# Routing from eight scores a half, two value pieces beside the heads, and expert rows spread anew, in a two-layer decoder trunk

## The chip, the cores and the metric

The kernel runs on one core of a Trainium2 chip. The core has five engines with a queue each: TensorE (PE in the rows, with its weight loads as PEld), VectorE (DVE), ScalarE (ACT), GpSimd (POOL) and SyncE (SP), and 16 DMA engines. The metric is the device time of one execution in microseconds, the median of three runs.

## The reference

Two layers work on 512 tokens of 2048 features in float32. Layer 0 mixes tokens with a gated DeltaNet, layer 1 with stick-breaking attention; beside either stands a cross-attention into 256 memory tokens. Each layer ends with a PEER layer, in which every token picks 32 single-neuron experts out of 16384. Cut to what matters here:

```python
p = x @ gdn_w_in[li]                                 # (or sb_w_in): q, k, v, z, b, a, qm
mix = gated_deltanet(q, k, v, z, b, a, ...)          # layer 0; stick_breaking(q, k, v) in layer 1
mem_o = memory_attention(qm, mem, mem_w_kv[i])
y = jnp.concatenate([mix, mem_o], -1) @ w_out[i]
x = layer_norm(DN_ALPHA * x + y, ...)
x = layer_norm(DN_ALPHA * x + peer(x, ...), ...)

def peer(x, w_q, sub_keys, u_tab, v_tab):            # 4 heads, 2 halves of 128 scores each
    s = einsum('thpc,pnc->thpn', qry, sub_keys)
    sv, si = lax.top_k(s, 16)
    cand = sv[:, :, 0, :, None] + sv[:, :, 1, None, :]     # 16 x 16 pair sums a head
    cv, ci = lax.top_k(cand, 8)
    expert = i1 * 128 + i2                                  # of the 8 best pairs
    out = (gelu(x . u_tab[expert]) * softmax(cv)) @ v_tab[expert]
```

In the DeltaNet q, k and v first pass a causal convolution over 4 tokens and a silu. Each head solves a triangular system of 64 tokens a chunk, with keys scaled by beta and by decays, and then runs a scan over chunks. The eight largest pair sums always lie among the pairs of the eight largest scores of each half, since a score with eight greater ones in its half has eight greater sums.

## The kernel before

**Units and stages.** The work is cut into four units, a layer times a half of 256 tokens: u0 and u1 are layer 0, u2 and u3 layer 1. A unit passes through the same stages. *proj*: eight weight pieces of 256 columns (`by_feature`, L752); in layer 0 ScalarE copies each out, VectorE convolves it (L1619 to L1627) and ScalarE applies silu. *mix*: the heads. *memory*: the cross-attention. *out*: eight pieces of the output projection. *back*: layer norm, queries (L1137) and scores (L1149) of the first tile of 128 tokens, its routing on VectorE, then the same of the second tile; meanwhile TensorE turns the next unit's input (L772, L785). The loops are written out in Python, so the program is one straight order on each engine.

**The heads of layer 0.** They go in four pairs (`delta_heads`). TensorE turns keys and values (`ktok` L873, `vtok` L877); VectorE scales the turned keys by beta and decay (Kp, L1672) and by the rest of the decay (Kd, L1676), ScalarE scales the values (L1361) and takes the exponential of the decays (L1367). Then five levels follow, in which TensorE, ScalarE and VectorE alternate (L928, L1237, L1716), building the inverse. Between the steps TensorE runs *fills* (L825): matmuls of pieces that depend on nothing in the heads (z and qm, and in u0 the memory's keys and values). A table, `TARGETS`, says how many fill matmuls stand at each of the 60 beats: (pieces - 1) x 32 / 60, so 4.8 in u0 with ten pieces and 2.7 in u1 with six.

**Weights.** All pieces come over SyncE's queue into two buffers in turn (2 MB each, L560 on), so a piece is asked for when TensorE has left the piece two before it.

**Expert rows.** The experts of unit u-1 are worked off during unit u, those of u3 in a tail behind everything. A unit has 64 slots of 128 experts each (a slot holds one expert for every token of a tile). For each, GpSimd gathers 1 MB of u_tab and 1 MB of v_tab by indirect DMA (L700) into rings of three buffers, VectorE makes a *dot row* (L1978) and a *value row* (L2016, `VR = VR * coef + ...`); in the tail TensorE sums most values (L1184).

**What sets their order.** Where a row stands in VectorE's stream is written ahead: `plan` numbers TensorE's groups, and `STEPS_AT` gives each group the count of rows that must stand before VectorE's work on it. The count grows with the group's weight (`WEIGHTS`, or `cost`), scaled so that a unit's stages share the rows as `ROWS_IN` says, and the last step before the unit's first scores is `HELD_FROM`:

```python
scale = (rows_by[HELD_FROM[u]] - rows_by[BEGUN]) / sum(ROWS_IN[u].values())
...
so_far += ROWS_IN[u][a] * WEIGHT[n] / weights[a]
```

`routing` is a generator of steps; `queries` takes them `PARTS` at a time and puts rows between them.

Of the kernel before, what the change touches and what calls it, by code (L numbers as in the profile page):

```python
# [11 lines left out]
P = 128  # L12
CHUNK = 64
SUB = 4
# [4 lines left out]
HALF_TOPK = 16  # L19
# [10 lines left out]
def build(nc, x, x_turned, mem_turned, gdn_chunks, sb_chunks, kv_chunks, out_chunks, query_chunks, small, norms_in, wide_norms,  # L30
# [23 lines left out]
    NQRY = 2 * PH * P // WCOLS  # L54
    NKV = 2 * MH * P // WCOLS
# [50 lines left out]
    for u, (l, f) in enumerate(UNITS):  # L106
# [3 lines left out]
        FILLS.append(z[:2] + kv + z[2:3] + qm + z[3:] if l % 2 == 0 else v + qm)  # L110
# [51 lines left out]
    for u, (l, f) in enumerate(UNITS):  # L162
# [156 lines left out]
    with ExitStack() as ctx:  # L319
# [27 lines left out]
        convout = R[:, 6160:7184].rearrange("p (r b t) -> p r b t", r=2, b=2)  # L347
        sbkT = R[:, 3072:7168].rearrange("p (h t) -> p h t", t=S)
# [51 lines left out]
        iota16 = sb("iota16", [P, 16])  # L400
# [159 lines left out]
        def _(sp):  # L560
            def weights(*name):
# [11 lines left out]
                elif what in ("proj", "v", "z", "qm"):  # L573
                    w += {"proj": 0, "v": 8, "z": 8, "qm": 12}[what]
# [80 lines left out]
        def _(pool):  # L655
# [30 lines left out]
            link(pool.iota(iota16[:, :], [[1, 16]], base=0, channel_multiplier=0, allow_small_or_imprecise_dtypes=True))  # L686
# [41 lines left out]
        def _(pe):  # L728
# [61 lines left out]
            def project(u):  # L790
# [8 lines left out]
                for w in range(NFIRST):  # L799
                    by_feature(group("proj", u, w), weights("proj", u, w), xT, KT)  # L800
# [411 lines left out]
        def _(act):  # L1212
# [58 lines left out]
            def project(u):  # L1271
# [873 lines left out]
```

## Time and profile before

| | us |
|---|---|
| median of 3 runs (2692.55, 2693.1, 2702.75) | 2693.1 |
| the profiled execution, its own time | 2701.22 |
| its span in the trace | 2699.2 |
| TensorE busy | 2279.0 (84%) |
| VectorE busy | 1667.2 (62%) |
| GpSimd busy | 765.6 (28%) |
| ScalarE busy | 569.0 (21%) |
| granted TensorE clock, mean | 0.927 |

The span runs from the first to the last instruction; the execution's own time has 2 us around it. Busy shares are means over stages that differ much, so the table is only a first look. DMA moved 809.81 MB, 536.90 of them through the indirect gathers. Where each stage begins and ends was taken from TensorE's groups: mix is 146.9 to 390.3 in u0, 723.5 to 1002.1 in u1, 1412.5 to 1555.6 in u2 and 1931.3 to 2091.6 in u3; u1's projection starts at 594.0; the tail starts at 2300.1.

### The profile page before, as it was taken

To read this page: it belongs to the slowest core of one execution; us is meant where nothing else is said; L and a number is where in the kernel's file an instruction comes from. 1 tells how busy PE (TensorE), PEld (TensorE's weight loads), DVE (VectorE), ACT (ScalarE), POOL (GpSimd) and SP (SyncE) were. 2 spreads that over 40 slices of the span, in tenths; PEclk is the share of its full clock that TensorE was granted. 3 is DMA by queue.
4 is the path that set the end of the run, shared out by engine and by line. 5 is a ranking of instruction groups with operands and counts; after the bars stand their busy time and mean duration, and the time that the engine had idled before them with its cause. 6 is when DMAs were issued, how large, how long until landed. Compare 5 with 4: busy or idle time off the path is not lost. (4 is left out here: it accounts for less than half of the span.)

```text
span 2699.2 us, 28428 instructions
## 1 busy us (share of the span) xinstructions
PE 2279.0 (84%) x11428; PEld 1891.1 (70%) x11428; DVE 1667.2 (62%) x2369; ACT 569.0 (21%) x1056; POOL 765.6 (28%) x553
## 2 busy tenths in 40 slices
PE   7999998999878878899999749959999788077675
PEld 6888887898767667788788637858888678032222
DVE  1233331257788884678657767787677777874554
ACT  1332221122422222031104310320343111010100
POOL 1000000002333231422233433213344332454452
PEclk9999999999988878899999869979999889589998
DMA  4431124467977775988899989879999998989997
GB/s 179 149 117 63 65 84 177 174 234 287 367 281 281 269 269 199 421 322 342 341 412 379 401 336 407 335 284 368 386 391 370 360 403 330 355 353 423 376 423 286
DMA packets 95905, 809.81 MB, mean 300 GB/s; under 512 B 10592, under 2 KB 10656, under 8 KB 12064
## 3 DMA queue, kind: packets, MB, share of 16 engines
q0 software_dynamic: 73728, 536.90, 50.2%
q1 hardware_dynamic: 22048, 271.11, 25.3%
q8 instruction: 91, 1.49, 0.2%
q14 instruction: 38, 0.31, 0.0%
HBM read 799.58 MB, written 8.39 MB: 299 GB/s over the span
## 5 line engine op out<-in xcount | busy, mean ns | idle before, releaser
L1978 DVE CUSTOM_DVE_ANT_0 UR<-UR,X 128x2048 f32<-128x2048 f32 x256 | 588.2, 2298 | 209.1 <-DMA UR<-in_peer_u,idx 201.9
L700 POOL DMA_INDIRECT VR<-in_peer_v,idx x253 | 385.0, 1522 | 1086.8 <-DVE VR L2016 908.3
L700 POOL DMA_INDIRECT UR<-in_peer_u,idx x256 | 364.7, 1425 | 807.1 <-DVE idx L1963 571.5
L2016 DVE SCALAR_TENSOR_TENSOR VR<-VR,coef 128x2048 f32<-128x2048 f32 x186 | 437.1, 2350 | 106.4 <-DMA VR<-in_peer_v,idx 103.5
L1184 PE MATMUL acc<-VR,diag 128*128 128x512 f32 x472 | 230.8, 638 | 146.8 <-DMA VR<-in_peer_v,idx 69.7
L1184 PEld LDWEIGHTS acc<-VR,diag 128*128 128x128 f32 x472 | 92.0, 204 | 285.0 <-issue 166.5
L825 PE MATMUL acc<-XT,W 128*128 128x256 f32 x1024 | 268.4, 409 | 0.0
L760 PE MATMUL banks<-W,MIX 128*128 128x256 f32 x1032 | 236.1, 391 | 21.9 <-DMA W<-in_out_chunks 15.4
L752 PE MATMUL banks<-XT,W 128*128 128x256 f32 x1152 | 252.7, 381 | 0.0
L752 PEld LDWEIGHTS banks<-XT,W 128*128 128x128 f32 x1152 | 219.5, 191 | 32.9 <-issue 3.2
L760 PEld LDWEIGHTS banks<-W,MIX 128*128 128x128 f32 x1032 | 202.1, 197 | 55.3 <-issue 26.5
L825 PEld LDWEIGHTS acc<-XT,W 128*128 128x128 f32 x1024 | 199.0, 203 | 35.7 <-issue 8.5
L752 PE MATMUL acc<-XT,W 128*128 128x256 f32 x896 | 200.8, 386 | 7.5 <-ACT XT L1258 7.5
L752 PEld LDWEIGHTS acc<-XT,W 128*128 128x128 f32 x896 | 173.2, 194 | 34.3 <-issue 10.2
L1137 PE MATMUL banks<-XT,W 128*128 128x128 f32 x1344 | 160.2, 282 | 14.8 <-DMA W<-in_query_chunks 12.2
L1137 PEld LDWEIGHTS banks<-XT,W 128*128 128x128 f32 x1344 | 157.7, 198 | 17.2 <-issue 16.3
L760 PE MATMUL acc<-W,MIX 128*128 128x256 f32 x504 | 115.9, 392 | 11.5 <-DMA W<-in_out_chunks 6.8
L760 PEld LDWEIGHTS acc<-W,MIX 128*128 128x128 f32 x504 | 99.0, 197 | 27.8 <-issue 13.6
L823 PE MATMUL acc<-W,XT 128*128 128x256 f32 x512 | 114.3, 380 | 0.0
L823 PEld LDWEIGHTS acc<-W,XT 128*128 128x128 f32 x512 | 96.8, 191 | 12.9
L1237 ACT ACTIVATE MIX<-banks 128x256 f32<-128x256 f32 x95 | 36.4, 383 | 279.1 <-PE banks L928 128.9
L1137 PE MATMUL acc<-XT,W 128*128 128x128 f32 x704 | 82.2, 278 | 6.6 <-DMA W<-in_query_chunks 6.1
(353 smaller groups left out, 2692.6 us busy)
## 6 DMA issues: line engine op xcount, KB each, us to landing
W<-in_gdn_chunks SPq DMA_DIRECT2D x28, 2048.0 KB, 8.5
W<-in_sb_chunks SPq DMA_DIRECT2D x28, 2048.0 KB, 11.8
W<-in_out_chunks SPq DMA_DIRECT2D x32, 1536.0 KB, 10.3
W<-in_query_chunks SPq DMA_DIRECT2D x24, 2048.0 KB, 9.0
W<-in_kv_chunks SPq DMA_DIRECT2D x8, 2048.0 KB, 8.5
X<-in_x SPq DMA_DIRECT2D x3, 2048.0 KB, 9.6
R<-in_wide_norms SPq DMA_DIRECT2D x4, 1024.0 KB, 8.8
UR<-in_peer_u,idx POOLq DMA_INDIRECT x256, 10.8
```

The source lines that it names most:

```text
L700: pool.indirect_dma_start(ring[:, n % RING, :], None, rows, bass.IndirectOffsetOnAxis(idx[:, u % 2, t, s:s + 1], 0)).then_inc(landed[n % R ...
L752: last = pe.matmul(sub(ps, 2)[:, b, :], w[:, k, b * P:b * P + P], src[:, k, :], start=(k == 0), stop=(k == kt - 1))
L760: last = pe.matmul(sub(ps, 2)[:, i, :], src[:, k, t * P:t * P + P], w[:, k, :], start=(k == 0), stop=(k == kt - 1))
L823: last = pe.matmul(ps, a[:, k, cols], w[:, k, :], start=(k == 0), stop=(k == KT - 1))
L825: last = pe.matmul(ps, w[:, k, cols], a[:, k, :], start=(k == 0), stop=(k == KT - 1))
L1137: last = pe.matmul(ps[:, b, :], a[:, k, b * P:b * P + P], xT[:, k, t * P:t * P + P], start=(k == 0), stop=(k == KT - 1))
L1184: last = pe.matmul(acc[:, c, :], a, ring[:, n % RING, 512 * c:512 * c + 512], start=first, stop=final)
L1237: read(act.activation(dst, src, func, scale=scale), *name)
L1978: dve.tensor_tensor_reduce(a, a, X[:, TU * UNITS[u][1] + k // SLOTS, :], 1.0, 0.0, ALU.mult, ALU.add, hdot[:, gi, k % GROUP:k % GROUP + 1] ...
L2016: dve.scalar_tensor_tensor(out=a, in0=a, scalar=c, in1=VR[:, m % RING, :], op0=ALU.mult, op1=ALU.add).then_inc(v_freed[m % RING], 1)
```

## The change

Four edits are made together.

1. *Routing.* A half's scores give their first eight alone; `match_replace` and the second round of maxima and indices go. The pairs are 8 x 8 instead of 16 x 16, and the tables that turn a pair's place into indices shrink with them.
2. *Scaled keys.* Kp and Kd are made by ScalarE, between its `seg` and `vtok` steps.
3. *Value pieces.* In u1 the last two projection pieces (values of the last four heads) are no longer in the projection but among the fills, which are eight now (3.7 matmuls a beat). VectorE convolves them in the second level of head pairs 1 and 2, and ScalarE's silu stands in the fourth level.
4. *Rows.* `ROWS_IN`, one number of `HELD_FROM` and the weights of the first projection pieces change.

```diff
+    FIRST_OF = (NFIRST, NFIRST - 2, NFIRST, NFIRST)
-    ROWS_IN = ({}, {"proj": 20, "mix": 60, "memory": 5, "out": 22, "back": 5},
-               {"proj": 26, "mix": 50, "memory": 6, "out": 24, "back": 6},
-               {"proj": 22, "mix": 47, "memory": 6, "out": 23, "back": 5})
-    HELD_FROM = (0, 130, 130, 118)
+    ROWS_IN = ({}, {"proj": 19, "mix": 56, "memory": 5, "out": 25, "back": 7},
+               {"proj": 32, "mix": 47, "memory": 5, "out": 23, "back": 5},
+               {"proj": 27, "mix": 51, "memory": 6, "out": 23, "back": 5})
+    HELD_FROM = (0, 130, 130, 124)
...
+        late = [("late", u, w) for w in range(FIRST_OF[u], NFIRST)]
+        if late:
+            FILLS.append([z[0], late[0], z[1], late[1], z[2]] + qm + z[3:])
...
-            load("proj", u, w)
-            plan("proj", u, w, cost=0.0 if w < 2 and u != 2 else 1.0)
+            if w < FIRST_OF[u]:
+                load("proj", u, w)
+                plan("proj", u, w)
...
+                experts_full(act, "ktok", u, j)
+                ps = sub(bank("ktok", u, j))
+                for i in range(SUB):
+                    h, t = 2 * j + i // 2, i % 2
+                    ins = act.activation(sub(Kp_of[f])[:, i, :], ps[:, t, :], ACT.Copy, scale=bexpg[:, t, h:h + 1])
...
+                    ins = act.activation(sub(Kd_of[f][j % 2])[:, i, :], ps[:, t, :], ACT.Copy, scale=eg[:, t, H + h:H + h + 1])
...
+                    if n == 3 and FIRST_OF[u] <= 5 + j < NFIRST:
+                        late_silu(u, 5 + j)
...
+            def late_conv(u, w):
+
+                fill_was_read(dve, "late", u, w)
+                link(dve.tensor_copy(convlate[:, :, 0:3], hist[:, 2 * w:2 * w + 2, :]))
+                convolve(w, convlate, vT[:, 2 * w - 8:2 * w - 6, :])
...
+                    if n == 1 and FIRST_OF[u] <= 5 + j < NFIRST:
+                        late_conv(u, 5 + j)
...
-            PARTS = 11
+            PARTS = 8
...
-                    ins = dve.max(tv[:, b, 0:8], s_sb[t][:, b, :])
...
-                        dve.max_index(ti[:, b, 0:8], tv[:, b, 0:8], s_sb[t][:, b, :])
-                        ins = dve.match_replace(s_wk[:, b, :], tv[:, b, 0:8], s_sb[t][:, b, :], -3.0e38)
...
-                    ins = dve.max(tv[:, b, 8:16], s_wk[:, b, :])
...
+                    ins = dve.max(tv[:, b, :], s_sb[t][:, b, :])
...
-                    ins = dve.max_index(ti[:, b, 8:16], tv[:, b, 8:16], s_wk[:, b, :])
+                    ins = dve.max_index(ti[:, b, :], tv[:, b, :], s_sb[t][:, b, :])
...
-                c4 = [P, PH, HALF_TOPK, HALF_TOPK]
+                c4 = [P, PH, TOPK, TOPK]
...
-                h3 = [P, SLOTS, HALF_TOPK]
+                h3 = [P, SLOTS, TOPK]
```

The effect of the fourth edit, counted in VectorE's order: dot and value rows together that stand ahead of a place, from the first row of u0's experts on (128 a unit).

| ahead of | before | now |
|---|---|---|
| u1's mixer | 28 | 27 |
| u1's memory attention | 88 | 83 |
| u1's first routing call | 121 | 121 |
| u2's memory attention | 212 | 215 |
| u2's first routing call | 249 | 249 |
| u3's memory attention | 332 | 339 |
| u3's first routing call | 366 | 372 |
| u3's second routing call | 392 | 392 |

Three places in the engines' orders follow. First VectorE in u2's first routing call, before: MIX holds the values and indices, R the scores, and the L2016 rows are value rows of u1's experts.

```order
L1916 MAX_INDEX MIX<-MIX,R 128x8
L1917 MATCH_REPLACE R<-MIX,R 128x128
L1921 MAX MIX<-R 128x8 x8
L2016 SCALAR_TENSOR_TENSOR VR<-VR,coef 128x2048
L1925 MAX_INDEX MIX<-MIX,R 128x8 x8
L2016 SCALAR_TENSOR_TENSOR VR<-VR,coef 128x2048
L1928 CAST MIX<-MIX 128x128
L1932 TENSOR_TENSOR MIX<-MIX 128x1024
L1936 MAX MIX<-MIX 128x8 x4
L1939 MAX_INDEX MIX<-MIX 128x8 x4
```

The same place after the change (value rows are L2039 there):

```order
L1944 MAX MIX<-R 128x8 x8
L1948 MAX_INDEX MIX<-MIX,R 128x8 x8
L2039 SCALAR_TENSOR_TENSOR VR<-VR,coef 128x2048
L1951 CAST MIX<-MIX 128x64
L1955 TENSOR_TENSOR MIX<-MIX 128x256
L2039 SCALAR_TENSOR_TENSOR VR<-VR,coef 128x2048
L1959 MAX MIX<-MIX 128x8 x4
L1962 MAX_INDEX MIX<-MIX 128x8 x4
```

Between the maxima and the pair sums one set of index searches is left, and the value rows stand closer together in the call.

Second, TensorE at the end of u1's projection and the start of its first head pair, before: a piece is 32 matmuls of L752 from the turned input XT (two blocks of 128 columns by 16 blocks of features; the trace records each as two), L849 sums squares, L854 turns the gates, L825 is a fill.

```order
L752 MATMUL banks<-XT,W 128x256 x32
L849 MATMUL banks<-MIX,ones 128x512
L854 MATMUL acc<-ident,bg 16x128 x2
L752 MATMUL acc<-XT,W 128x256 x32
L873 MATMUL banks<-ident,R 128x128 x2
L877 MATMUL banks<-ident,R 128x128 x4
L825 MATMUL acc<-XT,W 128x256 x2
L885 MATMUL banks<-R,ident 128x256 x4
L825 MATMUL acc<-XT,W 128x256 x3
```

And after:

```order
L757 MATMUL acc<-XT,W 128x256 x32
L855 MATMUL acc<-MIX,ones 128x512
L757 MATMUL banks<-XT,W 128x256 x32
L855 MATMUL banks<-MIX,ones 128x512 x2
L860 MATMUL banks<-ident,bg 16x128 x2
L879 MATMUL acc<-ident,R 128x128 x2
L883 MATMUL acc<-ident,R 128x128 x4
L831 MATMUL acc<-XT,W 128x256 x3
L891 MATMUL banks<-R,ident 128x256 x4
L831 MATMUL acc<-XT,W 128x256 x4
```

No piece stands between the last sums of squares any more, and the fills between the head's steps are three and four matmuls instead of two and three.

Third, ScalarE in a first head pair of layer 0, before: L1355 makes `seg`, L1361 scales the values, L1367 is the exponential of the decays with its table load, L1372 copies a turned block.

```order
L1355 ACTIVATE MIX<-tri_gt,g 128x128 x4
L1361 ACTIVATE X<-acc,bg 128x128 x4
L1367 ACT_TABLE_LOAD
L1367 ACTIVATE MIX<-banks 128x512
L1372 ACTIVATE R<-acc 128x2x256
```

And after:

```order
L1365 ACTIVATE MIX<-tri_gt,g 128x128 x4
L1372 ACTIVATE X<-banks,bexpg 128x128 x4
L1376 ACTIVATE X<-banks,eg 128x128 x4
L1381 ACTIVATE X<-acc,bg 128x128 x4
L1387 ACT_TABLE_LOAD
L1387 ACTIVATE MIX<-banks 128x512
L1392 ACTIVATE R<-acc 128x2x256
```

The eight scalings of the keys stand ahead of the exponential.

## Rows read from the trace of the kernel before

**Rows 1.** Stretches by stage: window, length, engines' busy us, PEclk, DMA share, GB/s.
```profile
core 0: us, PE busy (x) PEld busy (x) DVE busy (x) ACT busy (x) POOL busy (x), PEclk, DMA share, GB/s
146.90:390.30 243.40, 243.05 (x1439) 213.45 (x1438) 87.51 (x175) 64.78 (x142) 0.00 (x0) 0.99 0.22 79
594.00:723.50 129.50, 128.24 (x604) 112.51 (x605) 100.39 (x210) 39.82 (x52) 39.08 (x26) 0.96 0.81 317
723.50:1002.10 278.60, 219.41 (x1184) 185.61 (x1183) 239.14 (x280) 70.20 (x145) 90.47 (x63) 0.86 0.73 276
1049.60:1154.60 105.00, 91.89 (x384) 78.18 (x384) 63.20 (x61) 7.62 (x11) 39.59 (x22) 0.90 0.90 373
1154.60:1286.70 132.10, 126.28 (x864) 118.40 (x864) 106.88 (x240) 30.97 (x67) 28.54 (x26) 0.99 0.86 332
1286.70:1412.50 125.80, 120.90 (x544) 103.70 (x544) 71.72 (x54) 10.27 (x21) 39.59 (x27) 0.99 0.92 375
1412.50:1555.60 143.10, 123.41 (x592) 108.44 (x592) 105.86 (x79) 54.59 (x71) 58.49 (x41) 0.93 0.95 385
1700.50:1807.90 107.40, 75.58 (x609) 73.96 (x608) 81.53 (x163) 32.94 (x71) 19.83 (x16) 0.87 0.79 310
1807.90:1931.30 123.40, 120.90 (x544) 103.71 (x544) 88.84 (x129) 7.80 (x16) 46.05 (x29) 0.99 0.92 368
1931.30:2091.60 160.30, 159.55 (x801) 142.24 (x802) 113.84 (x88) 70.77 (x87) 73.66 (x45) 1.00 0.94 373
2216.60:2300.10 83.50, 71.22 (x576) 69.89 (x576) 63.06 (x121) 21.01 (x51) 17.43 (x12) 0.92 0.84 328
2362.00:2690.00 328.00, 234.46 (x480) 93.43 (x480) 179.50 (x213) 36.29 (x81) 154.17 (x114) 0.93 0.93 379
```

**Rows 2.** Waits in u1's mixer: who waits for whom, us, times, longest.
```profile
PE banks L928 <- DVE R L1716: 19.7, 10, 4.2
...
PEld banks L905 <- DVE X L1676: 8.4, 1, 8.4
```

**Rows 3.** VectorE's groups in u1's mixer: shapes, count, busy us, mean ns, idle before.
```profile
L1978 DVE CUSTOM_DVE_ANT_0 UR<-UR,X 128x2048 f32<-128x2048 f32 x32 | 73.6, 2299 | 2.3 <-DMA UR<-in_peer_u,idx 1.2
L2016 DVE SCALAR_TENSOR_TENSOR VR<-VR,coef 128x2048 f32<-128x2048 f32 x31 | 72.9, 2351 | 1.4 <-DMA VR<-in_peer_v,idx 0.5
```

**Rows 4.** Stretches of first routing calls in u0, u2 and u3.
```profile
558.30:578.80 20.50, 19.63 (x176) 19.46 (x175) 19.81 (x93) 1.00 (x3) 0.35 (x1) 1.00 0.57 206
1747.00:1792.50 45.50, 29.23 (x244) 28.55 (x242) 36.31 (x100) 5.42 (x9) 9.99 (x9) 0.90 0.90 347
2262.10:2305.70 43.60, 31.92 (x266) 31.25 (x264) 42.69 (x108) 4.34 (x9) 6.36 (x7) 0.96 0.84 323
```

**Rows 5.** VectorE's groups in u0's first routing call.
```profile
L1917 DVE MATCH_REPLACE8 R<-MIX,R 128x128 f32<-128x128 f32 x8 | 2.2, 275 | 0.0
L1925 DVE FIND_INDEX8 MIX<-MIX,R 128x8 uint32<-128x128 f32 x8 | 2.1, 286 | 0.0
L1921 DVE MAX8 MIX<-R 128x8 f32<-128x128 f32 x8 | 1.6, 278 | 0.0
...
L1936 DVE MAX8 MIX<-MIX 128x8 f32<-128x256 f32 x4 | 1.4, 414 | 0.0
L1951 DVE TENSOR_TENSOR R<-MIX,iota 128x512 f32<-128x512 f32 x2 | 1.3, 689 | 0.0
...
L1932 DVE TENSOR_TENSOR MIX<-MIX 128x1024 f32<-128x1024 f32 x1 | 1.2, 1226 | 0.0
...
L1917 DVE MATCH_VALUE_LOAD R<-MIX,R 128x8 f32 x8 | 0.6, 71 | 0.0
```

**Rows 6.** TensorE's timeline in u2's back: start, us, idle before and its releaser.
```profile
1801.38 1.94 PE L785 MATMUL banks<-ident,X 128*128 128x128 f32 x8 [19.91 <-DVE X L1832]
```

**Rows 7.** Timeline of all engines at u0's first head pair.
```profile
147.89 0.62 DVE L1625 TENSOR_SCALAR R<-R,small_sb 128x256 f32<-128x256 f32 x2
148.54 2.71 DVE L1627 SCALAR_TENSOR_TENSOR R<-R,small_sb 128x256 f32<-128x256 f32 x6
...
151.29 1.13 DVE L1672 TENSOR_SCALAR X<-banks,bexpg 128x128 f32<-128x128 f32 x4
...
152.99 1.11 ACT L1361 ACTIVATE X<-acc,bg 128x128 f32<-128x128 f32 x4
...
160.33 0.63 PE L912 MATMUL acc<-ident,R 128*128 128x128 f32 x4 [0.23 <-DVE R L1699]
```

**Rows 8.** TensorE's timeline in u1's projection: one of its pieces.
```profile
665.32 13.98 PE L752 MATMUL acc<-XT,W 128*128 128x256 f32 x64
```

**Rows 9.** VectorE's groups in u1's projection.
```profile
L1978 DVE CUSTOM_DVE_ANT_0 UR<-UR,X 128x2048 f32<-128x2048 f32 x16 | 36.7, 2292 | 0.5
...
L2016 DVE SCALAR_TENSOR_TENSOR VR<-VR,coef 128x2048 f32<-128x2048 f32 x7 | 16.4, 2349 | 0.1
```

**Rows 10.** DMA issues of the page: count, KB each, us to landing.
```profile
W<-in_gdn_chunks SPq DMA_DIRECT2D x28, 2048.0 KB, 8.5
W<-in_sb_chunks SPq DMA_DIRECT2D x28, 2048.0 KB, 11.8
```

More of the change, by code:

```diff
@@ L18 @@
 GROUP = 8
-HALF_TOPK = 16
 TOPK = 8
@@ L572, in weights @@
                     src = kv_chunks[a, w]
-                elif what in ("proj", "v", "z", "qm"):
-                    w += {"proj": 0, "v": 8, "z": 8, "qm": 12}[what]
+                elif what in ("proj", "late", "v", "z", "qm"):
+                    w += {"proj": 0, "late": 0, "v": 8, "z": 8, "qm": 12}[what]
                     src = gdn_chunks[w] if UNITS[a][0] == 0 else sb_chunks[w]
@@ L1283, in silu @@
                 def silu(w):
+                    if w >= FIRST_OF[u]:
+                        return
                     act.wait_ge(conv_made, 8 * f + w + 1)
@@ L1317, in evict @@
                         dst = qmT[:, 2 * i:2 * i + 2, :]
+                    elif what == "late":
+                        dst = convlate[:, :, 3:3 + T]
                     elif what == "v":
@@ L1356, in delta_heads @@
                 ins.then_inc(seg_made, 1)
+                experts_full(act, "ktok", u, j)
[3 more added lines that the diff above has]
+                    ins = act.activation(sub(Kp_of[f])[:, i, :], ps[:, t, :], ACT.Copy, scale=bexpg[:, t, h:h + 1])
+                ins.then_inc(kv_scaled, 1)
+                for i in range(SUB):
+                    h, t = 2 * j + i // 2, i % 2
+                    ins = act.activation(sub(Kd_of[f][j % 2])[:, i, :], ps[:, t, :], ACT.Copy, scale=eg[:, t, H + h:H + h + 1])
+                read(ins, "ktok", u, j)
                 experts_full(act, "vtok", u, j)
@@ L1619, in project, with convolve @@
                     link(dve.tensor_copy(hist[:, 2 * w:2 * w + 2, :], convin[:, r, :, T:T + 3]))
-                    for i in range(4):
-                        for b in range(2):
-                            c, o = convw[:, 2 * w + b, i:i + 1], convout[:, r, b, :]
-                            src = convin[:, r, b, i:i + T]
-                            if i == 0:
-                                ins = dve.tensor_scalar(o, src, c, None, ALU.mult)
-                            else:
-                                ins = dve.scalar_tensor_tensor(out=o, in0=src, scalar=c, in1=o, op0=ALU.mult, op1=ALU.add)
-                            if i == 3 and b == 1:
-                                link(ins, conv_made)
-                            elif b == 1:
-                                link(ins)
+                    convolve(w, convin[:, r, :, :], convout[:, r, :, :])
+            def convolve(w, before, after):
+                for i in range(4):
+                    for b in range(2):
+                        c, o = convw[:, 2 * w + b, i:i + 1], after[:, b, :]
+                        src = before[:, b, i:i + T]
+                        if i == 0:
+                            ins = dve.tensor_scalar(o, src, c, None, ALU.mult)
+                        else:
+                            ins = dve.scalar_tensor_tensor(out=o, in0=src, scalar=c, in1=o, op0=ALU.mult, op1=ALU.add)
+                        if i == 3 and b == 1:
+                            link(ins, conv_made)
+                        elif b == 1:
+                            link(ins)
+            def late_conv(u, w):
+                fill_was_read(dve, "late", u, w)
+                link(dve.tensor_copy(convlate[:, :, 0:3], hist[:, 2 * w:2 * w + 2, :]))
+                convolve(w, convlate, vT[:, 2 * w - 8:2 * w - 6, :])
             def gates(u):
@@ L1665, in delta_heads @@
                 f = UNITS[u][1]
[L1666 to L1677 removed]
+                kbT, Lm = kbT_of[f], Lm_of[f]
+                qgT, levels = qgT_of[f], (Lm, kbT)
+                experts.before("ktok", u, j)
                 scan(u, j - 1, 0)
```

59 lines of the change are left out of this document (24 added, 35 removed).

## The prediction

> **What bounds the kernel now.** The first view is the table of stretches, cut where TensorE's stream passes from one stage of a unit to the next [rows 1]. Look at three columns in it: TensorE's busy time against the length, VectorE's, and the share of the DMA engines. Unit 0's mixer (146.9 to 390.3) is full of TensorE: 243.05 of 243.4 us. So is unit 1's projection, 128.24 of 129.5. Unit 1's mixer is another matter: TensorE 219.41 of 278.6, at 0.86 of its clock, and VectorE 239.14. From unit 2 on the DMA share stands at 0.92 to 0.95 in projection and mixer, and the last 328 us, all of them expert rows, run at 0.93. So there are three regimes: TensorE until 723, VectorE until 1002, and from 1287 on mostly the DMA engines, with holes where VectorE's own chain holds the rows back: 1700 to 1808 (share 0.79) and 2217 to 2300 (0.84).
>
> The second view, the waits of unit 1's mixer [rows 2], shows who is late there: TensorE waits for VectorE's subtraction of a level (19.7 us in ten waits), and once 8.4 us for the scaled keys. The third, VectorE's groups in that stretch [rows 3], says with what: 32 dot rows of 2.30 us, with as many value rows beside them. Fourth are the stretches of three routing calls [rows 4] and the groups inside one of them [rows 5]: in unit 0, with no rows beside it, a call takes 20.5 us and VectorE is busy for 19.81 of them. Last, the place where a call's end is waited for: TensorE stands still for 19.91 us before it turns unit 3's input, until VectorE has normalised it [rows 6].
>
> **The change part by part.** *Routing.* The second round goes: eight replacements and eight maxima (L1917 with its loads 2.2 + 0.6 us, L1921 1.6) and eight index searches (2.1 + 0.6, as L1925's, of which one set stays) [rows 5]; their starts overlap a little, so I count 6.1 us, not 7.1. The pair sums fall from 1024 to 256 elements: 1.23 us to about 0.42, by a 128x256 operation between the 0.28 of 128 elements and the 0.69 of 512. The six 512-wide operations (L1951, L1955, L1959) lose 0.27 each, 1.6 us. The four maxima and four searches over 64 instead of 256 lie below every row; between no gain and their whole 3 us I take 1.5, since 128 to 256 elements cost 0.13 each. The sum is 10.0 us a call, eight calls, 80 us of VectorE. What is worth something is decided per call. Unit 0's first call lies under TensorE's queries: 0. Second calls run under the next projection: they only free VectorE. Unit 2's first call is on the path [rows 6], but in its stretch the DMA share is 0.90 already [rows 4] and its value rows come through three buffers; I take 7 of the 10. The last unit's first call is VectorE's own, 42.69 of 43.6 us at DMA share 0.84 [rows 4].
>
> *Scaled keys on ScalarE.* Eight scalings of 128x128 a head leave VectorE. Four of them take 1.13 us there, and ScalarE's four of the same shape (L1361) 1.11 [rows 7], so 2.25 us a head move, 9 us out of unit 1's mixer. In unit 0 ScalarE now comes to its exponential of the decays 2.2 us later in the first head; VectorE waits on it, and TensorE's turn of the inverse has only 0.23 us of wait now [rows 7], so it is late by about 2: **+2 us** (0 to 4). In later heads ScalarE idles between these steps. The Trainium skill, "ScalarE: Activation LUTs", section "Rules for kernel authors", says multiplications belong on VectorE, which it calls up to three times faster per element in bf16; by a threefold price this term would be about +6, but the rows, in float32 from PSUM, show equal times, and the sum goes by them.
>
> *Value pieces beside heads.* Unit 1's projection loses two of eight pieces, each 13.98 us of TensorE [rows 8]; the mixer's fills get them, eight pieces instead of six. By TensorE the projection falls to 101.5 us. VectorE has in it: 100.39 now, less 10 of routing, less two convolutions (0.62 and 2.71 us, with the copies around them about 3.7, 7.4 together [rows 7]), plus the rows. By VectorE's order 27 rows stand ahead of the mixer (28 before), while at 723.5 only 16 dot rows and 7 value rows were done [rows 9], 23; so plus 4 x 2.33: 92. It fits. DMA: 317 GB/s x 129.5 us = 41 MB now; four rows of 1.05 MB more and two weight pieces of 2.1 MB less leave 41. At 385 GB/s, as in unit 2's mixer where rows and weights run together, that is 107 us. Bounds 101.5 (TensorE alone) and 119 (at 345 GB/s). **-23 us.**
>
> The mixer: VectorE 239.1, less 8 rows (63 in that stretch [rows 3]; after it, of the 83 less 27 that are ordered there, one or two run behind its end, as 2 of 88 do now) x 2.33 = 18.6, less 9.0, plus 7.4 of convolutions: 219. TensorE: 27.6 more; at full clock the total is 219.4 x 0.86 + 27.6, about 216. Both engines now carry the same. Below, the length is 235, if the waits nearly vanish; above, if fills and rows stand in one chain and nothing overlaps, 278.6 + 27.6 - 18.6 - 9.0 + 7.4 = 286. Unit 0's mixer, with 4.8 fill matmuls a beat, keeps TensorE at 100%, so longer fills there are cover and not chain; the coming 3.7 a beat (2.7 now) lie toward it. I keep 35 of VectorE's 39 idle us: 254. **-25 us.** Behind it, 38 rows instead of 33 stand between the mixer and unit 1's first routing call; DMA shares there are 0.90 and 0.86, so about half of 5 x 2.77 hides: **+4** (0 to 14). (2.77 us is a row's 1.05 MB at the last stretch's 379 GB/s.) Unit 1's last stage is TensorE's, 126.28 of 132.1: nothing changes.
>
> *Rows set anew.* Unit 2 puts 3 more rows ahead of its memory attention, unit 3 puts 7. Unit 2's projection has 8% of 125.8 us of DMA left, 10 us, against 3 x 2.77 = 8.3, and VectorE starts 10 us sooner. So the rows are hidden there, and behind it three rows fewer shorten the out stage by some 5 us. With the 7 of the routing: **-12** for unit 2 (-20 to +3). Unit 3: 7 x 2.8 = 20 us of rows, of which projection (8% of 123.4) and mixer (6% of 160.3) can take 19 at best; I let 6 appear: **+6** (0 to 20). In return the stretch from its first routing call has 6 rows fewer, 16.6 us, and two calls shorter by 10 where VectorE is the limit; the DMA engines give back only what they idle, 16% of 43.6 us and 7% of a part of the tail, so I count 3.4: **-20** (-28 to -8).
>
> Sum: +2 - 23 - 25 + 4 - 12 + 6 - 20 = **-68 us**. The profiled execution took 2701.2 us, the median 2693.1; the 8 us between them lie in no stage that I use, so the same 68 come off: **2625 us**.
>
> **The rivals.** *A: the DMA engines take it back.* Speaks for it: shares of 0.92 to 0.95 from 1287 on, and the bytes do not change. Then units 2, 3 and the tail give nothing and the projection only 10: +2 - 10 - 25 + 4, 2664 us. Against it: the holes of 0.79 and 0.84 end on VectorE's chain, which gets shorter.
> *B: the mixer is a chain.* If longer fills add to the levels instead of lying under rows, it takes 286 us, not 254: 2657. For it: TensorE waits on VectorE level by level [rows 2]. Against it: unit 0's mixer.
> *C: it ends slower, because weights land late.* A piece is asked for when TensorE leaves the buffer, 13.98 us ahead of its use; in unit 2 and 3 it lands after 11.8 us, in the quieter units after 8.5 [rows 10]. Denser rows queue ahead of it. Units 1 to 3 load 88 pieces (32, 28, 28); from a landing time of 14.9 us on, 0.93 us late each, 82 us are lost, and the kernel is slower by the 0.5% below. At 15.2 us it is 107 lost: 2732. Against it: the same bytes in all, and only the projections get denser.
> *D: more than I count.* The mixer at 235, unit 2 at its -20, the tail at -28 and +0 for unit 3: 2584.
> *E: no change,* A and B both: 2697.
>
> **How the numbers follow.** The runs before span 0.4%, so 0.5%, 13.5 us, is about what can be told from no change. Forecast, a gain of 45 to 95: 0.60. A or B alone, 14 to 45: 0.18. D: 0.08. E: 0.07. C: 0.07. Faster 0.86, same 0.07, slower 0.07. The range runs from D's edge, 2588, to a little past A, 2672; of the forecast's own bounds the mixer's 235 to 286 is the widest part.
>
> **What would show it.** Unit 1's projection in about 107 us and its mixer in about 254, with TensorE's clock above 0.86; a routing call without rows in about 10.5 us; the 19.91 us before unit 3's turn down to about 13; unit 0's mixer 2 us longer, with a wait at the turn of the inverse; from unit 3's first routing call to the end some 20 us less. I am wrong if the mixer stays above 275, if weight pieces land after 14 us, or if unit 3 gives away more than the tail returns.

## The result and the profile after

The changed kernel takes 2676.4 us (median of 6 runs, 2666.78 to 2683.96), the kernel before beside it 2695.6. The ratio is 0.9934, 95% interval 0.9912 to 0.9957: faster, by 19 us instead of the 68 forecast, and just outside the range that ended at 2672. The profiled executions differ by 25 us (2676.3 and 2701.2), and the stages can be laid beside each other. First the stretches of the changed kernel, with the columns and in the order of [rows 1], each cut where its own stage begins and ends; unit 0's back stage (the second line) is added.

```profile
core 0: us, PE busy (x) PEld busy (x) DVE busy (x) ACT busy (x) POOL busy (x), PEclk, DMA share, GB/s
147.50:394.30 246.80, 244.78 (x1439) 214.70 (x1438) 78.87 (x143) 73.06 (x174) 0.00 (x0) 0.98 0.22 78
525.10:604.70 79.60, 71.02 (x608) 69.55 (x606) 24.60 (x73) 22.96 (x56) 3.00 (x3) 0.98 0.61 237
604.70:706.60 101.90, 100.64 (x474) 87.83 (x474) 80.80 (x151) 27.19 (x37) 33.74 (x24) 0.95 0.87 344
706.60:994.70 288.10, 239.40 (x1313) 203.71 (x1313) 229.07 (x259) 88.97 (x193) 71.91 (x60) 0.90 0.71 267
1041.00:1143.10 102.10, 87.02 (x385) 74.79 (x384) 64.18 (x58) 7.36 (x10) 31.69 (x23) 0.95 0.95 394
1143.10:1290.10 147.00, 129.53 (x864) 122.00 (x864) 99.79 (x172) 32.81 (x70) 36.22 (x33) 0.93 0.86 343
1704.90:1802.10 97.20, 73.88 (x609) 72.44 (x608) 67.91 (x117) 32.80 (x71) 19.94 (x13) 0.91 0.83 322
2213.90:2293.20 79.30, 69.13 (x577) 67.92 (x576) 44.70 (x81) 19.44 (x49) 13.38 (x8) 0.96 0.77 295
```

| part | before | after | difference | forecast |
|---|---|---|---|---|
| u0 mixer | 243.4 | 246.8 | +3.4 | +2 |
| u0 back stage | 73.1 | 79.6 | +6.5 | 0 |
| u1 projection | 129.6 | 102.0 | -27.6 | -23 |
| u1 mixer | 278.6 | 288.0 | +9.4 | -25 |
| u1 memory and out | 152.5 | 148.5 | -4.0 | +4 |
| u1 back stage | 132.1 | 147.0 | +14.9 | 0 |
| u2 | 521.2 | 512.0 | -9.2 | -12 |
| u3 up to its first routing call | 454.3 | 455.0 | +0.7 | +6 |
| from there to the end | 437.0 | 417.1 | -19.9 | -20 |

The rest of unit 0 adds 0.9, and the sum is -25. The totals behind unit 1 came near the forecast; what makes them up did not, as the runs below show. Three stages missed by more: unit 1's mixer, its back stage, and unit 0's back stage.

**Unit 1's mixer** begins with a wait that the kernel before did not have. The waits of this stretch (us, times, longest) show it in the second row; the first is the wait for the levels, which was 19.7 us in ten waits [rows 2]:

```profile
PE banks L934 <- DVE R L1747: 22.2, 14, 3.5
...
PE acc L879 <- DVE R L1696: 13.5, 1, 13.5
```

L879 turns the first keys, and L1696 is VectorE's normalising of queries and keys. Counted from TensorE's last group of the projection to the first turned keys the wait is 14.1 us, and it is counted so below. Its cause stands in the timelines of the same 15 us, first ScalarE's:

```profile
704.78 0.60 ACT L1243 ACTIVATE R<-banks 128x512 f32<-128x512 f32 x1 [7.53 <-PE banks L757]
705.39 1.28 ACT L1294 ACT_TABLE_LOAD   x1
706.69 0.63 ACT L1294 ACTIVATE R<-R 128x512 f32<-128x512 f32 x1
707.33 1.28 ACT L1552 ACT_TABLE_LOAD   x1
708.63 0.21 ACT L1552 ACTIVATE gel<-hdot 128x8 f32<-128x8 f32 x1
708.85 1.28 ACT L1352 ACT_TABLE_LOAD   x1
710.15 0.69 ACT L1352 ACTIVATE MIX<-banks,eps 128x512 f32<-128x512 f32 x1
710.85 1.28 ACT L1355 ACT_TABLE_LOAD   x1
712.15 0.63 ACT L1355 ACTIVATE MIX<-MIX 128x512 f32<-128x512 f32 x1
712.80 1.28 ACT L1294 ACT_TABLE_LOAD   x1
714.09 0.63 ACT L1294 ACTIVATE R<-R 128x512 f32<-128x512 f32 x1
714.74 1.28 ACT L1352 ACT_TABLE_LOAD   x1
716.03 0.69 ACT L1352 ACTIVATE MIX<-banks,eps 128x512 f32<-128x512 f32 x1
716.74 1.28 ACT L1355 ACT_TABLE_LOAD   x1
718.03 0.63 ACT L1355 ACTIVATE MIX<-MIX 128x512 f32<-128x512 f32 x1
```

From TensorE's last piece on, ScalarE does a copy, silu, gelu, logarithm, exponential, silu, logarithm and exponential, and seven of the eight load a table first: nine of the 13.9 us are loads. VectorE is late at the same time:

```profile
709.08 2.35 DVE L2039 SCALAR_TENSOR_TENSOR VR<-VR,coef 128x2048 f32<-128x2048 f32 x1
...
711.67 2.36 DVE L2001 CUSTOM_DVE_ANT_0 UR<-UR,X 128x2048 f32<-128x2048 f32 x1
...
713.96 2.34 DVE L2039 SCALAR_TENSOR_TENSOR VR<-VR,coef 128x2048 f32<-128x2048 f32 x1
716.34 2.29 DVE L2001 CUSTOM_DVE_ANT_0 UR<-UR,X 128x2048 f32<-128x2048 f32 x1
...
718.55 1.41 DVE L1696 SCALAR_TENSOR_TENSOR R<-R,MIX 128x512 f32<-128x512 f32 x2
```

Four rows stand between its last convolution and the normalising. Before, both chains ran under the last two pieces on TensorE, which are now fills behind the wait.

**Unit 1's back stage** has a wait of TensorE for VectorE's normalised input. From out's end to the first turned block it was 0.8 us before. Now VectorE has two rows to do first, the second of which waits 2.98 us for its gather, and it adds out's last columns only at 1149.59, 6.5 us after TensorE has finished out:

```profile
1147.37 2.29 DVE L2001 CUSTOM_DVE_ANT_0 UR<-UR,X 128x2048 f32<-128x2048 f32 x1 [2.98 <-DMA UR<-in_peer_u,idx]
...
1149.59 0.42 DVE L1852 SCALAR_TENSOR_TENSOR X<-X,banks 128x256 f32<-128x256 f32 x1
```

```profile
1154.57 3.65 PE L777 MATMUL banks<-ident,X 128*128 128x128 f32 x16 [11.50 <-DVE X L1865]
```

**Unit 0's back stage**: the last query piece is 5.26 us late, and after the pause it takes 9.01 us, where the piece before it took 7.38. GpSimd's first gathers start at 572.5, ahead of this piece, which is asked for at 576.1 and lands 13.3 us later. The kernel before asked for it at 571.9, had it after 8.4 us and began its gathers at 578.5; its piece waited 0.31.

```profile
576.84 7.38 PE L1143 MATMUL banks<-XT,W 128*128 128x128 f32 x64 [0.77 <-DMA W<-in_query_chunks]
589.49 9.01 PE L1143 MATMUL acc<-XT,W 128*128 128x128 f32 x64 [5.26 <-DMA W<-in_query_chunks]
```

The stretches of the two pieces and of the pause between them (columns as above) give the granted clock and the DMA engines' share, which is full ahead of the late piece (the third row is the late piece itself):

```profile
576.84:584.22 7.38, 7.38 (x64) 7.19 (x64) 0.43 (x3) 0.00 (x0) 0.00 (x0) 1.00 0.99 414
584.22:589.49 5.27, 0.01 (x1) 0.03 (x1) 0.00 (x0) 0.38 (x1) 0.00 (x0) 1.00 1.01 429
589.49:598.50 9.01, 9.01 (x64) 8.82 (x64) 0.00 (x0) 0.00 (x0) 0.00 (x0) 0.81 0.46 197
```

Four signs came as forecast. Unit 0's first routing call is 9.7 us from its first maximum to its index, where it was some 20 [rows 4]: 562.55 to 572.23. The wait ahead of unit 3's turn is 13.16 instead of 19.91 [rows 6]. In unit 0's first head the turn of the inverse now waits 1.90 instead of 0.23 [rows 7]. Last, the weights' median landing times stand still at 8.5 and 11.8 us [rows 10]. One sign against it came too: the mixer is above 275.

```profile
1795.57 3.65 PE L790 MATMUL banks<-ident,X 128*128 128x128 f32 x16 [13.16 <-DVE X L1865]
...
162.59 0.63 PE L918 MATMUL acc<-ident,R 128*128 128x128 f32 x4 [1.90 <-DVE R L1730]
```

### The profile page after: what moved, and what is told of

It is laid out like the page before. It is cut to its first block, busy times and chain, and to the rows that moved or that the text cites. A ratio compares the mean times of both kernels' runs of the same rounds, so it can differ in the third digit from the quotient of the medians.

```text
span 2674.2 us, 28089 instructions
## 1 busy us (share of the span) xinstructions
PE 2269.2 (85%) x11428; PEld 1885.0 (70%) x11428; DVE 1571.6 (59%) x1983; ACT 583.2 (22%) x1118; POOL 737.6 (28%) x553
## 4 chain that ended last, share of the span: by engine, by line
PE 53%; DMA 25%; DVE 13%; issue 3%; ACT 3%; POOL 2%; SPq 0%; DVEq 0%; ACTq 0%; POOLq 0%
DMA VR<-in_peer_v,idx 14%; PE banks L757 11%; PE acc L831 7%; DMA UR<-in_peer_u,idx 7%; DVE VR L2039 5%; PE banks L765 4%; PE banks L1143 4%; PE acc L757 4%; PE acc L1190 3%; PE acc L765 3%; PE acc L1143 3%; DVE UR L2001 2%; DMA W<-in_query_chunks 2%; PE acc L829 2%; POOL VR L705 2%
## 5 line engine op out<-in xcount | busy, mean ns | idle before, releaser
L705 POOL DMA_INDIRECT VR<-in_peer_v,idx x253 | 373.3, 1475 | 1136.0 <-DVE VR L2039 940.6
L705 POOL DMA_INDIRECT UR<-in_peer_u,idx x256 | 348.5, 1361 | 763.8 <-DVE idx L1986 566.4
L2039 DVE SCALAR_TENSOR_TENSOR VR<-VR,coef 128x2048 f32<-128x2048 f32 x186 | 437.1, 2350 | 141.5 <-DMA VR<-in_peer_v,idx 138.8
L757 PE MATMUL banks<-XT,W 128*128 128x256 f32 x1344 | 299.6, 385 | 7.2 <-ACT XT L1264 7.2
L757 PEld LDWEIGHTS banks<-XT,W 128*128 128x128 f32 x1344 | 258.6, 193 | 47.3 <-issue 11.7
L831 PE MATMUL acc<-XT,W 128*128 128x256 f32 x1152 | 289.4, 399 | 0.0
L831 PEld LDWEIGHTS acc<-XT,W 128*128 128x128 f32 x1152 | 220.3, 199 | 39.2 <-issue 9.2
L1143 PEld LDWEIGHTS banks<-XT,W 128*128 128x128 f32 x1344 | 156.2, 197 | 18.5 <-issue 17.4
L757 PE MATMUL acc<-XT,W 128*128 128x256 f32 x576 | 127.6, 384 | 0.0
L757 PEld LDWEIGHTS acc<-XT,W 128*128 128x128 f32 x576 | 111.0, 193 | 16.3 <-issue 1.0
## 6 DMA issues: line engine op xcount, KB each, us to landing
W<-in_sb_chunks SPq DMA_DIRECT2D x28, 2048.0 KB, 11.8
```

The costliest lines, as they stand in the source:

```text
L705: pool.indirect_dma_start(ring[:, n % RING, :], None, rows, bass.IndirectOffsetOnAxis(idx[:, u % 2, t, s:s + 1], 0)).then_inc(landed[n % R ...
L757: last = pe.matmul(sub(ps, 2)[:, b, :], w[:, k, b * P:b * P + P], src[:, k, :], start=(k == 0), stop=(k == kt - 1))
L831: last = pe.matmul(ps, w[:, k, cols], a[:, k, :], start=(k == 0), stop=(k == KT - 1))
L1143: last = pe.matmul(ps[:, b, :], a[:, k, b * P:b * P + P], xT[:, k, t * P:t * P + P], start=(k == 0), stop=(k == KT - 1))
L2039: dve.scalar_tensor_tensor(out=a, in0=a, scalar=c, in1=VR[:, m % RING, :], op0=ALU.mult, op1=ALU.add).then_inc(v_freed[m % RING], 1)
```

## The experiments

Ratios are to the kernel before on the same chip, with 95% intervals. Stage lengths come from one profile each; kernels with the same program in unit 1's mixer differ there by up to 8 us (274.0 and 273.9 from the first turned keys on in two, 269.4 and 277.4 in two others), so differences below that decide nothing.

### One edit, or all but one

**Routing alone** on the kernel before:

```diff
-            PARTS = 11
+            PARTS = 8
-                    ins = dve.max(tv[:, b, 0:8], s_sb[t][:, b, :])
+                    ins = dve.max(tv[:, b, :], s_sb[t][:, b, :])
...
```

> The kernel before with the routing edit alone. Theory P (the gain of routing is real in units 2 and 3, and unit 0 pays for it, since the first gathers start earlier and the last query piece lands later): unit 0's back stage 73 to about 79 us, unit 1's projection and mixer within 4 us of before, unit 2's back stage about 10 us shorter, the end from unit 3's first routing call on about 8 shorter; in all 12 to 18 us faster, ratio about 0.994. Rival Q (routing lies under rows and transfers everywhere): no stage moves by over 3 us, ratio 0.999 to 1.001.

Ratio 0.9968 (0.9950 to 0.9986), 9.5 us of the medians. Unit 0's back stage is 79.3, unit 1's projection 129.6 and its mixer 282.0; unit 2's back stage is 6.5 shorter, and the stretch from unit 3's first routing call to the end 14.0 (437.0 to 423.0). Theory P holds by place, not by size: it named 10 and 8, and the total is somewhat under its 12.

**Routing and the new table of rows**, all pieces in the projection, keys on VectorE:

```diff
-    HELD_FROM = (0, 130, 130, 118)
+    HELD_FROM = (0, 130, 130, 124)
...
```

> The kernel before with the routing edit and the new table of rows; all pieces in unit 1's projection, keys scaled by VectorE. Theory P (ScalarE's scalings lengthen the mixer by some 4 us, the fewer rows shorten it by 1 to 2 us each): unit 1's mixer 261 to 268 us against 267 with ScalarE's scalings. Rival Q (the scalings give VectorE's 9 us back to the mixer): 274 to 278.

Ratio 0.9966 (0.9944 to 0.9989): by itself the table moves nothing that can be told. Unit 1's mixer is 272.8, between both theories, 9 less than with routing alone. Its back stage is 147.3 against 131.7, with 13.41 us of waiting ahead of the turn; the 5 rows that left the mixer cost all of it and more.

**All but the late pieces:**

```diff
-    FIRST_OF = (NFIRST, NFIRST - 2, NFIRST, NFIRST)
+    FIRST_OF = (NFIRST, NFIRST, NFIRST, NFIRST)
```

> The changed kernel with all eight pieces of unit 1 in its projection again. Theory P (the two pieces hid VectorE's normalising of the keys, and their matmuls lengthen the mixer by nearly what the projection loses): unit 1's projection 28 us longer than in the changed kernel, the wait of 13.5 us before the first turned keys gone, its mixer 20 to 28 us shorter, so projection and mixer together 388 to 398 against 390; total within 8 us of the changed kernel. Rival Q (the pieces bring about the 23 us forecast and something else eats them): projection and mixer together over 410, 20 us or more slower than the changed kernel.

Ratio 0.9975 (0.9956 to 0.9993), 12 us of the medians above the changed kernel, a little more than P's 8. Projection and mixer take 129.6 and 267.0, together 396.6 against 390.0, and the wait is gone. So the two pieces bring 7 us in these stages, not 28: 14 go to the wait and 7 to the mixer behind it, though 7 lie within the spread of 8. The rest of the 12 is not placed.

**All but the table of rows:**

```diff
-    HELD_FROM = (0, 130, 130, 124)
+    HELD_FROM = (0, 130, 130, 118)
...
```

> The changed kernel with the old table of rows and the old weights of the projection pieces. Theory P (rows taken out of unit 1's mixer come back at the full price of their transfer behind it): unit 1's mixer 6 to 10 us longer than in the changed kernel, its out and back stages together about 10 to 12 shorter, so unit 1 within 4 us; the end from unit 3's first routing call on some 8 to 10 longer; in all 5 to 12 us slower than the changed kernel, ratio to before about 0.997. Rival Q (the table is what spoils unit 1): unit 1 at least 10 us shorter than in the changed kernel, ratio 0.990 or less.

Ratio 0.9929 (0.9911 to 0.9948), as fast as the changed kernel. Unit 1 is 686.0 against 685.4: projection 7 and mixer 5 longer, back stage 12 shorter, so within P's 4 us. The loss that P expected later did not come: unit 2 is 10.5 longer and unit 3 8.1 shorter, and from unit 3's first routing call to the end it takes 2.4 us more (419.5), where P named 8 to 10.

**All but the scaled keys** (VectorE scales them, as before):

```diff
-                    ins = act.activation(sub(Kp_of[f])[:, i, :], ps[:, t, :], ACT.Copy, scale=bexpg[:, t, h:h + 1])
...
+                    ins = dve.tensor_scalar(sub(Kp)[:, i, :], ps[:, t, :], bexpg[:, t, h:h + 1], None, ALU.mult)
...
```

> The changed kernel with the scaled keys made by VectorE again. Theory P (ScalarE's scalings cost unit 0 little and give unit 1 some of VectorE's time): unit 0's mixer 243 to 244 us (3 less), unit 1's mixer 2 to 8 us longer; total within 5 us of the changed kernel. Rival Q (ScalarE, now late in every head pair, is what holds unit 1's mixer): unit 1's mixer 10 to 20 us shorter, total 10 to 20 faster.

Ratio 0.9890 (0.9862 to 0.9918), 15 us of the medians below the changed kernel. Unit 0's mixer is 243.5, as said. Unit 1's is 283.5, and with its memory attention 9.5 shorter. The total is what Q named, the mixer is not, and a later kernel with the same scalings had it at 291.5. The profiled executions are 18 us apart: 3 in unit 0, 6 in unit 1 and the rest behind it, no stage by more than the spread. That ScalarE's scalings gain nothing is shown; that they lose all of the 15 us is not (the intervals just overlap), nor where.

### Where the price lies

**The gathers held back:**

```diff
+                            if u == 0 and k == 0:
+                                m = max(LOADS[name] for name in LOADS if name[:2] == ("qry", 0))
+                                pool.wait_ge(w_landed[m % 2], 16 * (m // 2 + 1))
```

> The changed kernel, in which GpSimd holds unit 0's first gathers until the last query piece of unit 0 has landed. Theory P (the earlier gathers delayed that piece): unit 0's back stage 73 to 75 us instead of 79.6, unit 1's projection at 102 as it is; 4 to 7 us faster than the changed kernel. Rival Q (the gathers' delay comes back as rows that are late in unit 1, or the stage is long for another reason): back stage over 78, or unit 1 longer by 5 or more; within 2 us of the changed kernel.

Ratio 0.9890 (0.9870 to 0.9911). Unit 0's back stage is 73.0, as in every kernel with this edit (73.0 to 73.2) and in none of the eleven that have the new routing without it (79.1 to 79.7). The piece that was late no longer waits:

```profile
577.17 7.38 PE L1146 MATMUL banks<-XT,W 128*128 128x128 f32 x64 [1.07 <-DMA W<-in_query_chunks]
584.54 7.38 PE L1146 MATMUL acc<-XT,W 128*128 128x128 f32 x64
```

The mechanism is shown. The profiled executions differ by 7.5 us, of which this stage is 6.6; the medians differ by 12, and the rest lies in no stage that I can name.

**The mixer without rows**, with eight fills and, with `FIRST_OF` as in the run without late pieces, with six:

```diff
-    ROWS_IN = ({}, {"proj": 19, "mix": 56, "memory": 5, "out": 25, "back": 7},
+    ROWS_IN = ({}, {"proj": 19, "mix": 0, "memory": 5, "out": 60, "back": 28},
```

> The changed kernel with no expert rows in unit 1's mixer (all 56 moved behind it, so that the total is no measure; the mixer's length is). Theory P (levels and rows share VectorE, and the fills cover what there is to cover): the mixer from the first turned keys on takes 215 to 230 us, full of TensorE like unit 0's. Rival Q (levels, fills and late pieces form one chain whatever the rows): 250 or more.

> The same with all eight pieces in unit 1's projection and six fills: no rows in the mixer. Theory P: 27 us less than with the two late pieces, 188 to 203 us, as both are full of TensorE; then the late pieces cost the mixer their full price and only rows give them cover. Rival Q (a chain of levels, with idle time that the pieces fill): within 8 us of the one with late pieces.

Each was executed once (2785 and 2803 us, which as totals say nothing, since the rows come back behind the mixer). The mixers without rows, from the first turned keys on, first with eight fills, then with six, in which three rows still ran:

```profile
720.70:956.00 235.30, 228.25 (x1310) 198.59 (x1310) 82.26 (x152) 72.05 (x170) 0.04 (x1) 0.93 0.17 64
```

```profile
736.00:946.10 210.10, 195.06 (x1182) 169.81 (x1181) 85.76 (x149) 70.68 (x169) 3.81 (x2) 0.95 0.18 66
```

The same stretches with rows, in the changed kernel and in the one without late pieces:

```profile
720.70:994.70 274.00, 238.75 (x1311) 203.04 (x1310) 215.95 (x244) 76.14 (x176) 65.25 (x57) 0.92 0.70 262
```

```profile
734.30:1001.10 266.80, 216.24 (x1182) 182.66 (x1181) 218.93 (x240) 74.84 (x175) 67.16 (x58) 0.89 0.70 265
```

Without rows they take 235.3 and 210.1 us: the pieces cost 25 of their 28 here, and TensorE is busy for 97 and 93% of the time. Both are 5 to 7 us above P's ranges, and P's mechanism holds. With rows the two are 274.0 and 266.8, so the 56 rows of the changed kernel cost 39 us, 0.7 each, and 56 rows without the pieces 57 us, 1.0 each, not the 2.33 that they take on VectorE. The pieces do lie under the rows: in company they cost 7, which is within the spread. Neither engine is full with rows: in the changed kernel TensorE idles for 35 of the 274.0 us and VectorE for 58.

**Rows taken from ahead of the mixer:**

```diff
-    ROWS_IN = ({}, {"proj": 19, "mix": 56, "memory": 5, "out": 25, "back": 7},
+    ROWS_IN = ({}, {"proj": 12, "mix": 68, "memory": 5, "out": 21, "back": 6},
```

> The changed kernel with unit 1's rows set otherwise: 20 instead of 27 stand ahead of its mixer, 68 instead of 56 in it, 33 instead of 38 behind it. Theory P (the wait of 14 us for the turned keys is VectorE's, late behind rows in the shortened projection, and rows in the mixer cost little): the wait falls under 3 us, the mixer from the first turned keys on stays within 8 us of 274, out and back together are 8 to 14 us shorter; unit 1 at 655 to 672 against 685, ratio about 0.986. Rival Q (VectorE sets the mixer's length, each row its 2.33 us): the mixer from the turned keys on grows by 20 to 28 us, unit 1 stays within 6 us of 685.

Ratio 0.9933 (0.9909 to 0.9957), no change against the changed kernel, though unit 1 is 676.2 in the profile. Rows in the mixer are cheap (280.8 from the turned keys on for 12 more), and out and back are 9 shorter. But the wait stays at 12.1: VectorE, with two of its four rows gone, waits for ScalarE's last exponential.

```profile
715.20 0.63 ACT L1355 ACTIVATE MIX<-MIX 128x512 f32<-128x512 f32 x1
```

```profile
715.94 0.69 DVE L1696 SCALAR_TENSOR_TENSOR R<-R,MIX 128x512 f32<-128x512 f32 x1 [2.88 <-ACT MIX L1355]
```

**Fewer table loads** instead:

```diff
-                    if 4 <= w < 8:
+                    if FIRST_OF[u] < NFIRST and w >= 6:
+                        if w == 6:
+                            inverse(u, 2, 3)
+                    elif 4 <= w < 8:
...
```

> The changed kernel, in which ScalarE takes the last two inverse norms of unit 1 together (two logarithms, then two exponentials, then the silu) instead of one after the other with a silu between, so with fewer table loads; rows as in the changed kernel. Theory S (the 14 us before the first turned keys are ScalarE's chain of functions, each with its table load of 1.28 us): the wait falls to 7 to 11 us, unit 1 is 3 to 6 us shorter, the rest as it is. Rival R (VectorE's rows are the wait): it stays at 13 to 15.

Ratio 0.9920 (0.9900 to 0.9940). The wait is 14.1 as before, though ScalarE's second exponential now ends 9.1 us after its copy began, not 13.9. VectorE comes to the normalising without any idle time, behind its rows:

```profile
714.37 2.29 DVE L2006 CUSTOM_DVE_ANT_0 UR<-UR,X 128x2048 f32<-128x2048 f32 x1
...
716.59 1.41 DVE L1701 SCALAR_TENSOR_TENSOR R<-R,MIX 128x512 f32<-128x512 f32 x2
```

**Both together** (the two diffs above):

> The changed kernel with the last two inverse norms paired on ScalarE and unit 1's rows as in the run with 68 in the mixer (20 ahead of it). Theory V (two chains of nearly one length end at the same place: ScalarE's functions with their table loads, and VectorE's rows ahead of the normalising; either alone keeps the wait): the wait before the first turned keys falls to 5 to 9 us, from 12 to 14 with one of the two. Rival W (a third thing holds the keys): it stays at 11 or more.

Ratio 0.9898 (0.9865 to 0.9930). The wait is 9.3 us, and 9.2 in a second kernel with both; just above V's 9, where one edit alone left 12.1 and 14.1. Two chains of nearly one length ended at the same place. What is left is VectorE's again: the normalising follows the two rows that remain without idle time, and ScalarE's second exponential had ended 1.3 us earlier.

```profile
PE acc L879 <- DVE R L1701: 8.6, 1, 8.6
```

```profile
714.24 1.15 ACT L1360 ACTIVATE MIX<-MIX 128x512 f32<-128x512 f32 x2
714.34 2.35 DVE L2044 SCALAR_TENSOR_TENSOR VR<-VR,coef 128x2048 f32<-128x2048 f32 x1
...
716.72 1.42 DVE L1701 SCALAR_TENSOR_TENSOR R<-R,MIX 128x512 f32<-128x512 f32 x2
```

### All repairs

Keys on VectorE, gathers held and norms paired, with three tables for unit 1: 64 rows in its mixer, 68, and the changed kernel's 56.

```diff
+    ROWS_IN = ({}, {"proj": 19, "mix": 64, "memory": 5, "out": 19, "back": 5},
...
```

> Four repairs on the changed kernel: keys scaled by VectorE, unit 0's gathers held back, the last two inverse norms paired, and unit 1's rows at 64 in its mixer and 30 behind it. Theory P (the places are separate): unit 0 at 593 to 597 us, the wait before the turned keys 7 to 11, unit 1 at 655 to 670, in all 2635 to 2655, ratio 0.978 to 0.986. Rival Q (the same time is counted several times): above 2655, ratio over 0.986.

> All repairs with the other table of rows: keys scaled by VectorE, unit 0's gathers held back, inverse norms paired, 20 rows ahead of unit 1's mixer, 68 in it and 33 behind. Theory V: unit 0 at 593 to 597, the wait before the keys 5 to 9, unit 1 at 660 to 672, in all 2640 to 2655, ratio 0.980 to 0.986. Rival W (VectorE with the scalings and 68 rows makes the mixer longer by what the wait gives): unit 1 at 678 or more, ratio 0.988 or more.

> The changed kernel and its own table of rows, with keys scaled by VectorE, unit 0's gathers held back and the last two inverse norms paired. Theory W (the repairs that failed to add up did so because 64 or 68 rows beside VectorE's scalings fill its part of the mixer): with 56 rows the mixer is back at 280 to 286 us, unit 0 at 593 to 597, unit 1 at 674 to 680, in all 2645 to 2660, ratio 0.982 to 0.987. Rival X (what one stage gives back, transfers in the next take): mixer as said, total over 2660.

Ratios 0.9882 (0.9855 to 0.9910), 0.9878 (0.9846 to 0.9910) and 0.9896 (0.9868 to 0.9924); medians 2663, 2666 and 2662. They don't add up: each is as fast as the gathers or the keys alone. Unit 0 ends at 594.0, 597.3 and 598.8, the last two just past the 597 expected. Unit 1 is 685.6 in all three: the mixer is 306.2, 294.6 and 291.5, the back stage 130.8, 141.7 and 141.9. With 56 rows the mixer is not back at 280 to 286, and the total is just above W's 2660. But it misses by 5.5 us, less than the spread, and from the turned keys on it takes 277.4 against 292.0 with 64 rows and 285.4 with 68. So the number of rows takes part, and W is neither shown nor refuted; what the mixer gives back with fewer rows, the stages behind it take. Why the repairs don't add up stays open. All three beat the kernel before; the intervals of the first two, and of the gathers held back alone, lie below the changed kernel's (from 0.9912 up), and no one of these is told from another.

## Why the prediction was wrong

- **The step that failed** is the sum of unit 1's mixer: "Both engines now carry the same ... I keep 35 of VectorE's 39 idle us: 254." It treated the stretch as bound by VectorE's busy time, so each row taken out was to give 2.33 us and each scaling its full time. The runs show 210 us without rows and late pieces, 195 of them TensorE's, to which 56 rows add 57: about 1 us each. Eight rows and the scalings were to give 27.6; the kernel with both and without late pieces, in which 59 rows ran instead of 64, is 11.6 shorter than before. VectorE's busy time was nearly right (229 against 219, since 4 rows that I had placed ahead of the mixer ran in it); its idle time was not (59 against 35). TensorE's 216 us were counted at the full clock; it was busy for 239 at a granted clock of 0.90, so the two engines did not carry the same. And unit 0's mixer was read the wrong way: where TensorE is nearly full, longer fills have no cover, as the run without rows shows (25 of 28 us).
- **The wait of 14 us** was not in the sum. The projection without its last pieces was asked what VectorE and the DMA engines need, 92 and 107 us. It was not asked what runs between the last piece and the first keys: there ScalarE and VectorE have a chain of 14 us that the two pieces had covered. This is half of the projection's gain.
- **The projection itself** gave the two pieces whole, -27.6; the 107 us of transfers that I set above TensorE's 101.5 did not show. I had counted 41 MB; at 344 GB/s some 35 moved, and the 4 rows that ran in the mixer are part of the difference.
- **Unit 1's way from its mixer to its end:** +4 with 0 to 14 as bounds, for 5 rows of which half hide. They cost +10.9 together, inside the bounds but toward the upper one, with the turn's wait of 11.50. "Unit 1's last stage is TensorE's ... nothing changes" was wrong: it grew by 14.9. That the rows do it is shown by the run with routing and the new table (131.7 to 147.3); that the DMA engines had too little room for them in the out stage (394 GB/s at a share of 0.95, from 373 at 0.90) is argued.
- **Unit 0's first call** was costed at 0, as it lies under TensorE's queries. It did not lengthen anything by itself; but its end starts the gathers, 6 us earlier and now ahead of the transfer of the last query piece. That is rival C's mechanism, weights landing late, at one piece instead of 88, +6.5.
- **Scaled keys in unit 0:** +3.4 for +2, with the wait where I put it. In unit 1 the 9 us of VectorE were worth nothing that can be shown; by the medians the kernel is 15 us faster without this edit. The Trainium skill, "ScalarE: Activation LUTs", section "Rules for kernel authors", says that multiplications are VectorE's, which it gives as up to about three times faster per element in bf16. The totals lean that way (0.9890 against 0.9934), but not for that reason as far as a row shows: the times of this operation on the two engines, 1.13 and 1.11 us, are equal [rows 7].
- **Routing, units 2 and 3, the tail:** -9.2, +0.7 and -19.9 for -12, +6 and -20. The totals came near, their terms did not. Of the last 20 I gave 16.6 to six rows fewer and 3.4 to routing, priced by what the DMA engines idle. Routing alone gives 14.0 there, and the new table on top of it nothing (423.0 and 423.6) or, beside the other edits, 2.4 (419.5 to 417.1): that the two add up to 20 is luck. In unit 2 the gain lies in the back stage (107.4 to 97.2) and not, as I had 5 of it, in the out stage (94.0 and 93.8).
- **The rivals:** B named 286 for the mixer and 288 was measured, but not by its mechanism, since in company the pieces cost 7 of 28 and the wait 14, so that this is luck too. A, the DMA engines taking everything back from 1287 on, did not happen.

## What to carry to other kernels

Work that is taken out of a busy engine's stream uncovers the chain that ran under it: before the gain is counted, lay out that chain on the other engines, with its table loads, from the last input to the first use. A busy share near the length does not make an engine the bound of a stage that passes through several engines level by level; there a row's mean price is found by taking all of them out once. And a step that costs nothing where it stands can still cost by ending earlier, if its end starts transfers.

## What the runs showed of the hardware

Ahead of unit 1's mixer each change on ScalarE from one of silu, gelu, logarithm and exponential to another cost a table load of 1.28 us, also from a logarithm to the exponential behind it; pairing two of each took two loads away (seven to five). The Trainium skill, "ScalarE: Activation LUTs", section "What ACT_TABLE_LOAD costs", has about 1283 ns for the load, which the trace shows, and about 1380 ns for a drain beside it; here the next function starts 1.30 us after the load began, so the switch costs 1.30 us and not the sum, and the measurement decides. TensorE came out of 5.27 us without work at a granted clock of 0.81, a mean between its two levels of 1.2 and 2.4 GHz, and a piece of 7.38 us took 9.01.
